# Gate projection in column groups, denominators as a 129th column, identity products at the start, and a new order in the attention

### What does this kernel compute?

```python
# layer 0, the part that the change touches
xa, ga, q, k, v, o, ip, fp = jnp.split(xn @ w_in, idx, axis=-1)   # ip, fp: 4 gate columns each
i_pre, f_pre = ip + mb_i, fp + mb_f
num = w_inter * (q @ C) + s @ v
den = w_inter * (q @ n) + jnp.sum(s, axis=-1)
h = num / jnp.maximum(jnp.abs(den), jnp.exp(-m_t))
hb = rms_norm(h, mnorm_g) * jax.nn.sigmoid(o)

# layer 1, for each of 8 heads with two halves c = 0, 1
probs = jax.nn.softmax(jnp.where(allowed, q @ k.T * scale - slopes * dist, -jnp.inf))
diff = probs[:, :, 0] - lam * probs[:, :, 1]
out = rms_norm(diff @ v, norm_g) * (1.0 - lambda_init)
h = h + out @ w_o
```

### Which lines change?

Twenty products of the identity with itself are put ahead of the first projection. The gate weights get 32 columns (8 real, 24 zero); the 8 parts of the contraction go to 4 column groups of TensorE, whose four partial sums ScalarE copies out and a second small product with `gate_sums` adds up, after q0. The copied values get a column of ones for each head, so that the product with the values yields the denominator too; the numerators now lie in four banks, two heads in each. In ATTEND, P1 goes behind T2 and S4, QA behind T4, MA behind S6 and E0.

```diff
-ATTEND = ("S0 S1 P0 A0 A1 T0 S2 V0 B0 T1 S3 V1 B1 P1 T2 S4 V2 C0 T3 S5 V3 QA C1 MA T4 S6 E0 E1 V4 TA T5 DA S7 V5 "
+ATTEND = ("S0 S1 P0 A0 A1 T0 S2 V0 B0 T1 S3 V1 B1 T2 S4 P1 V2 C0 T3 S5 V3 C1 T4 QA S6 E0 MA E1 V4 TA T5 DA S7 V5 "
           "O0 T6 O1 V6 T7 V7 O2 O3").split()
...
-    ["xa0", "xa1", "gates", "q0", "q1"]
+    ["xa0", "xa1", "gparts", "q0", "gates", "q1"]
...
-        v_n = view(6160 + 2048, TT, W)
+        v_n = view(6160 + 2048, TT, MH, P + 1)
+        w_gate = view(5136, KT, 32)
+        gate_parts = view(5392, S)
+        gate_sums = view(5648, 36)
...
-        den_ps = psum[5]
-        num_ps = psum[6:8]
+        num_ps = [bank[:, 0:2 * (P + 1)].rearrange("p (h e) -> p h e", h=2) for bank in psum[4:8]]
...
+            pe.wait_ge(ident_ready, 1)
+            for _ in range(WARM):                                   # WARM = 20
+                pe.matmul(root_ps[:, 0:P], ident[:, :], ident[:, :], start=True, stop=True)
             project_raw(0, "xa0")
...
             for k in range(KT):
-                for g in range(2):
-                    ins = pe.matmul(bank_of("gates")[32 * g:32 * g + MH, 0:S], w_gate[:, k, g * MH:(g + 1) * MH],
-                                    xT[:, k, :], start=(k == 0), stop=(k == KT - 1), skip_group_check=True)
-            full(ins, "gates")
-            project_T(1, ["q0", "q1"])
+                g = k % 4
+                ins = pe.matmul(bank_of("gparts")[32 * g:32 * g + 32, 0:S], w_gate[:, k, :], xT[:, k, :],
+                                start=(k < 4), stop=(k >= 4), skip_group_check=True)
+            full(ins, "gparts")
+            project_T(1, ["q0"])
+            wait_free(pe, "gates")
+            wait_read(pe, "gparts")
+            pe.wait_ge(sums_ready, 1)
+            full(pe.matmul(bank_of("gates")[0:36, 0:S], gate_sums, gate_parts, start=True, stop=True), "gates")
+            project_T(1, ["q1"], 1)
...
-                pe.matmul(num_ps[0][:, vh], pb[:, 0:P], v_n[:, 0, vh], start=True, stop=True)
-                pe.matmul(num_ps[1][:, vh], pb[:, P:2 * P], v_n[:, 0, vh], start=True, stop=False)
-                pe.matmul(num_ps[1][:, vh], pb[:, 2 * P:3 * P], v_n[:, 1, vh], start=False, stop=True)
-                pe.matmul(den_ps[:, hd:hd + 1], pb[:, 0:P], ones[:, 0:1], start=True, stop=True)
-                pe.matmul(den_ps[:, MH + hd:MH + hd + 1], pb[:, P:2 * P], ones[:, 0:1], start=True, stop=False)
-                pe.matmul(den_ps[:, MH + hd:MH + hd + 1], pb[:, 2 * P:3 * P], ones[:, 0:1], start=False,
+                pe.matmul(num_ps[hd // 2][:, hd % 2, :], pb[:, 0:P], v_n[:, 0, hd, :], start=True, stop=True)
+                pe.matmul(num_ps[2 + hd // 2][:, hd % 2, :], pb[:, P:2 * P], v_n[:, 0, hd, :], start=True, stop=False)
+                pe.matmul(num_ps[2 + hd // 2][:, hd % 2, :], pb[:, 2 * P:3 * P], v_n[:, 1, hd, :], start=False,
                           stop=True).then_inc(num_done, 1)
...
-            act.dma_start(w_gate[:, :, :], gate_weights)\
+            act.wait_ge(gate_zeroed, 1)
+            act.dma_start(w_gate[:, :, 0:2 * MH], gate_weights)\
...
+            def copy_gates():
+                wait_full(act, "gparts")
+                free(act.activation(gate_parts, bank_of("gparts")[:, 0:S], ACT.Copy), "gparts")
...
+            dve.memset(w_gate[:, :, 2 * MH:], 0.0).then_inc(gate_zeroed, 1)
+            dve.memset(v_n[:, :, :, P:P + 1], 1.0)
+            dve.memset(gate_sums, 0.0).then_inc(gate_zeroed, 1)
...
+            same = ident[:, :].rearrange("p (g j) -> p j g", g=4)
+            dve.tensor_reduce(gate_sums[:, 0:MH], same[:, 0:MH, :], AX.X, ALU.add)
+            dve.tensor_reduce(gate_sums[:, 32:32 + MH], same[:, MH:2 * MH, :], AX.X, ALU.add).then_inc(sums_ready, 1)
             norm_mean(0)
...
-            link(dve.tensor_copy(den, den_ps[:, 0:8]))
+            for n, bank in enumerate(num_ps):
+                ins = dve.tensor_copy(den[:, 2 * n:2 * n + 2].unsqueeze(2), bank[:, :, P:P + 1])
+            link(ins)
...
-            for t in range(TT):
-                ins = dve.tensor_tensor(yb[:, t, :, :], num_ps[t][:, :].rearrange("p (h e) -> p h e", h=MH),
-                                        den[:, t * MH:(t + 1) * MH].unsqueeze(2).broadcast_to([P, MH, P]), ALU.mult)
+            for n, bank in enumerate(num_ps):
+                ins = dve.tensor_tensor(yb[:, n // 2, n % 2 * 2:n % 2 * 2 + 2, :], bank[:, :, 0:P],
+                                        den[:, 2 * n:2 * n + 2].unsqueeze(2).broadcast_to([P, 2, P]), ALU.mult)
```

More of the change, by code:

```diff
@@ L29 @@
 CHUNK = 64
+WARM = 20
 DH = 8
@@ L272, in build @@
         top8_no = sb("top8_no", [P, TT, 8], U32)
-        w_gate = sb("w_gate", [P, KT, 2 * MH])
         w_route = sb("w_route", [P, LAYERS, KT, NG + NE])
@@ L299, in build @@
         xc_f, r_f, i_f, t1_f, ga_f = flat
-        qT, kT, v_t, so = (view(6160 + 1024 * n, WT, S) for n in range(4))
-        v_n = view(6160 + 2048, TT, W)
+        qT, kT = (view(6160 + 1024 * n, WT, S) for n in range(2))
+        v_n = view(6160 + 2048, TT, MH, P + 1)
+        so = view(9240, WT, S)
+        w_gate = view(5136, KT, 32)
+        gate_parts = view(5392, S)
+        gate_sums = view(5648, 36)
         yb = view(6160, TT, MH, P)
         sq = view(7184, TT, MH, P)
-        lrow = view(10256, 256)
+        lrow = view(10264, 256)
         wbuf = r_f[:, 0:2 * (S + P)].rearrange("p (b w) -> p b w", b=2)
@@ L388, in build @@
         half_loaded = sem("half_loaded")
+        sums_ready = sem("sums_ready")
+        gate_zeroed = sem("gate_zeroed")
         blocks_zeroed = sem("blocks_zeroed")
@@ L844, in _ @@
             pe.wait_ge(gates_loaded, 16 * GATE_LOADS)
-            wait_free(pe, "gates")
+            wait_free(pe, "gparts")
             pe.wait_ge(xT_ready, 1)
             for k in range(KT):
-                for g in range(2):
-                    ins = pe.matmul(bank_of("gates")[32 * g:32 * g + MH, 0:S], w_gate[:, k, g * MH:(g + 1) * MH],
-                                    xT[:, k, :], start=(k == 0), stop=(k == KT - 1), skip_group_check=True)
-            full(ins, "gates")
-            project_T(1, ["q0", "q1"])
+                g = k % 4
[8 more added lines that the diff above has]
+            project_T(1, ["q1"], 1)
             pe.wait_ge(ident_ready, 1)
@@ L888, in head_values @@
                 pb = pbuf[:, hd % 2, :]
-                vh = slice(hd * P, (hd + 1) * P)
-                pe.matmul(num_ps[0][:, vh], pb[:, 0:P], v_n[:, 0, vh], start=True, stop=True)
-                pe.matmul(num_ps[1][:, vh], pb[:, P:2 * P], v_n[:, 0, vh], start=True, stop=False)
-                pe.matmul(num_ps[1][:, vh], pb[:, 2 * P:3 * P], v_n[:, 1, vh], start=False, stop=True)
-                pe.matmul(den_ps[:, hd:hd + 1], pb[:, 0:P], ones[:, 0:1], start=True, stop=True)
-                pe.matmul(den_ps[:, MH + hd:MH + hd + 1], pb[:, P:2 * P], ones[:, 0:1], start=True, stop=False)
-                pe.matmul(den_ps[:, MH + hd:MH + hd + 1], pb[:, 2 * P:3 * P], ones[:, 0:1], start=False,
+                pe.matmul(num_ps[hd // 2][:, hd % 2, :], pb[:, 0:P], v_n[:, 0, hd, :], start=True, stop=True)
+                pe.matmul(num_ps[2 + hd // 2][:, hd % 2, :], pb[:, P:2 * P], v_n[:, 0, hd, :], start=True, stop=False)
+                pe.matmul(num_ps[2 + hd // 2][:, hd % 2, :], pb[:, 2 * P:3 * P], v_n[:, 1, hd, :], start=False,
                           stop=True).then_inc(num_done, 1)
@@ L1338, in _ @@
             step_done()
+            copy_gates()
             copy_fill(pair(qT, 0), "q0")
@@ L1363, in _ @@
             for t in range(TT):
-                copy_fill(v_n[:, t, :], f"v{t}")
+                wait_full(act, f"v{t}")
+                free(act.activation(v_n[:, t, :, 0:P], bank_of(f"v{t}")[:, :].rearrange("p (h e) -> p h e", h=MH),
+                                    ACT.Copy), f"v{t}")
             step_done()
@@ L1622, in _ @@
                 .then_inc(lam_abs, 1)
+            dve.wait_ge(ident_ready, 1)
+            dve.wait_ge(gate_zeroed, 2)
+            same = ident[:, :].rearrange("p (g j) -> p j g", g=4)
+            dve.tensor_reduce(gate_sums[:, 0:MH], same[:, 0:MH, :], AX.X, ALU.add)
+            dve.tensor_reduce(gate_sums[:, 32:32 + MH], same[:, MH:2 * MH, :], AX.X, ALU.add).then_inc(sums_ready, 1)
             norm_mean(0)
-            dve.wait_ge(ident_ready, 1)
             diagonal()
```

### What did one profiled run look like?

How to read it: one execution, slowest core, us unless ns; L and a number is a source line. 1 busy time by engine, 2 the same in 40 slices (tenths; PEclk the granted TensorE clock), 3 DMA queues, 4 the chain that set the end, 5 groups by cost and what they waited for, 6 DMA issues and landing times.

```text
span 1160.4 us, 13937 instructions
## 1 busy us (share of the span) xinstructions
PE 868.4 (75%) x6212; PEld 450.5 (39%) x6212; DVE 218.9 (19%) x480; ACT 125.7 (11%) x324; POOL 23.6 (2%) x38
## 2 busy tenths in 40 slices
PE   6999996966665656478999798896666767666555
PEld 5868454322121212245667445443222323232212
DVE  3743331110011000011117443200101010000001
ACT  1312010000000001001102422000000000000002
POOL 1000000100000000000003000000000000000000
PEclk9999999997888887889999999999798888897888
DMA  9962689999999999999998327999999999999995
GB/s 359 429 254 89 247 333 430 425 428 428 428 428 428 426 429 428 428 426 428 426 426 382 145 73 295 408 428 427 427 429 426 428 427 427 428 426 429 425 428 245
DMA packets 32991, 441.63 MB, mean 381 GB/s; under 512 B 5024, under 2 KB 5152, under 8 KB 6176
## 3 DMA queue, kind: packets, MB, share of 16 engines
q1 hardware_dynamic: 32624, 440.13, 90.3%
q10 hardware_dynamic: 304, 0.56, 0.1%
HBM read 439.63 MB, written 1.05 MB: 380 GB/s over the span
## 4 chain that ended last, share of the span: by engine, by line
issue 39%; PE 34%; DMA 24%; DVE 2%; ACT 1%; SPq 0%; POOLq 0%; POOL 0%; DVEq 0%
DMA ring<-in_moe_slots 23%; PE bank L825 5%; PE bank L996 5%; PE bank L920 4%; PE bank L967 3%; PE bank L1048 3%; PE bank L981 2%; PE bank L777 1%; PE bank L953 1%; PE bank L1236 1%; PE bank L1181 1%; PE bank L836 1%; PE bank L1176 1%; PE bank L1042 1%; PE bank L1192 1%
## 5 line engine op out<-in xcount | busy, mean ns | idle before, releaser
L996 PE MATMUL bank<-ring,arena 128*32 128x512 f32 x2016 | 291.0, 713 | 167.6 <-DMA ring<-in_moe_slots 156.3
L996 PEld LDWEIGHTS bank<-ring,arena 128*32 128x32 f32 x2016 | 62.0, 120 | 353.9 <-DMA ring<-in_moe_slots 212.8
L967 PE MATMUL bank<-ring,arena 128*32 128x256 f32 x1280 | 83.2, 407 | 23.3 <-DMA ring<-in_moe_slots 19.1
L1896 DVE TENSOR_TENSOR arena<-bank,cols 128x512 f32<-128x512 f32 x32 | 22.1, 692 | 332.4 <-PE bank L953 332.4
L953 PEld LDWEIGHTS bank<-arena,xs 128*128 128x128 f32 x512 | 62.0, 198 | 33.7 <-issue 33.4
L981 PE MATMUL bank<-arena 128*128 128x256 f32 x256 | 71.2, 407 | 0.0
L953 PE MATMUL bank<-arena,xs 128*128 128x128 f32 x512 | 67.6, 287 | 2.1 <-DVE arena L1909 1.2
L967 PE MATMUL bank<-ring,hx 128*32 128x256 f32 x640 | 47.4, 449 | 28.8 <-DMA ring<-in_moe_slots 27.4
L967 PEld LDWEIGHTS bank<-ring,arena 128*32 128x32 f32 x1280 | 40.6, 116 | 63.0 <-DMA ring<-in_moe_slots 25.1
L1404 ACT ACTIVATE arena<-bank 128x512 f32<-128x512 f32 x16 | 9.6, 597 | 511.4 <-PE bank L996 511.4
L825 PE MATMUL bank<-hx,ring 128*128 128x256 f32 x256 | 56.6, 380 | 0.0
(11 more groups left out here) (258 smaller groups left out, 626.1 us busy)
## 6 DMA issues: line engine op xcount, KB each, us to landing
ring<-in_moe_slots SPq DMA_DIRECT2D x186, 2048.0 KB, 40.5
ring<-in_mixer_slots SPq DMA_DIRECT2D x15, 2048.0 KB, 22.0
arena<-in_moe_slots SPq DMA_DIRECT2D x4, 2048.0 KB, 10.1
hx<-in_moe_slots SPq DMA_DIRECT2D x2, 2048.0 KB, 7.8
ring<-in_mixer_slots SPq DMA_DIRECT2D x2, 1024.0 KB, 8.8
xs<-in_x_turned SPq DMA_DIRECT2D x2, 512.0 KB, 4.7
hx<-in_x SPq DMA_DIRECT2D x2, 512.0 KB, 8.3
out<-xs SPq DMA_DIRECT2D x2, 512.0 KB, 3.1
```

The source lines that it names most:

```text
L967: ins = pe.matmul(y[e * CAP:(e + 1) * CAP, 0:QUARTER], turned[:, f, e * CAP:(e + 1) * CAP], w[:, e, f, :], start=(f == 0), stop=(f == FT - ...
L996: ins = pe.matmul(hy[half][e * CAP:(e + 1) * CAP, :], xg[buf][:, n, e * CAP:(e + 1) * CAP], slot_e(step)[:, e, half * HALF:(half + 1) * HALF],
L1896: dve.tensor_tensor(xg[buf][:, part * GH:(part + 1) * GH, :], gather_ps[part][:, :].rearrange("p (k c) -> p k c", k=GH), cols[:, at:at + G ...
```

### How fast was the old version?

| what | value |
|---|---|
| median of the timed runs | 1163.73 us |
| the profiled execution: its time, and its span | 1162.12 us, 1160.4 us |
| busy: TensorE matmul, VectorE, ScalarE | 868.4, 218.9, 125.7 us |
| chain that ended last: matmul, DMA, issue | 34%, 24%, 39% |
| identity matrix written by GpSimd (timeline) | from 2.30 us, 0.29 us |
| first matmul | 9.36 us |
| column-group matmuls of the experts, 32 columns wide, moving 256 (L967) | 83.2 us busy in 1280 instructions |
| TensorE's second mixer: L1163 (P1) ends, next TensorE piece (T2) | 647.07 us, 649.65 us |
| T4 on TensorE starts | 665.03 us |

### What was expected?

It took TensorE to bound both mixers, with loads resuming as it frees slots; 6.1 us from the first mixer and 4.1 from the second, together 10.2 from 1163.7, gave 1153.5 us, range 1150.0 to 1158.0.

### Did it help?

The edit saved 1.4% of the run time.

| | before | after |
|---|---|---|
| median of 4 runs (range) | 1163.98 (1162.05 to 1166.46) | 1147.97 (1147.04 to 1148.32) |
| span of the profiled run | 1160.4 | 1146.5 |
| busy: matmul, VectorE, ScalarE | 868.4, 218.9, 125.7 | 869.9, 219.6, 125.9 |

The ratio is 0.9864, with a 95% interval of 0.9853 to 0.9875: 16.0 us less by the medians, 14.6 to 17.1 by the interval. Forecast were 10.2 us, and a time of 1150.0 at the least. The profiled run of before, 1162.12 us, was one of its fastest, so the two traces explain 13.9 us.

A forecast was written before the change was run, and what follows sets the result against it.

The forecast's parts named there:

- identity products: Start of the first mixer: run until the weights land at about 9.4 us, so the first projection starts fast; gain 2.3 us.
- gates in column groups: First mixer: gates costing 3.55 us become sixteen instructions of about 1.1 us plus a summing product of 0.43; gain 2.0 us.
- denominators as a column: First mixer: three denominator products, 0.56 us a head, replaced by a 129th column costing almost nothing; gain 2.2 us.
- 1024 pieces of 32 bytes: First mixer: gate weights land in smaller pieces than before while the first slot loads; 0.4 us taken off.
- Second mixer, first wait: With T2 ahead of P1, the third head's difference no longer waits for the last q part's addition; gain about 2.5 us.
- Second mixer, second wait: First-half squares (2.05 us) and their mean (0.2) move from between the exponentials and T4's difference to behind; gain 2.3 us.
- The allowance for new waits, 0.7 us: Second mixer: 0.7 us taken off the gains for new waits, leaving a sum of 4.1 us.

The follow-up runs named there:

- E1: Not a run: an entry of TensorE's list in ATTEND, in the second mixer, directly ahead of the output projection; no kernel or measured time bears this name.

### Why was the prediction wrong: right cause, second mixer undersized by half?

**Main cause.** TensorE was the bottleneck of both mixers, and the loads, which bound the rest, pause there until slots come free. The new kernel is faster because TensorE gets through the first mixer 6.2 us sooner and through the second 8.6 us sooner, and the lead reaches the end (0.7 us is lost between the mixers; it is 14.05 us where the output projection of the second mixer starts and 13.9 in the span). With the attention's list of entries alone put back, the kernel took 1156.54 us instead of 1147.97: the order is worth 8.6 us by the medians (8.0 by the profiled runs, 9.9 by the ratios to the kernel before). The rest of the change is worth 6.9 by the medians (that kernel against 1163.4 before), 5.9 by the ratio. The forecast said 6.1 for the first mixer and 4.1 for the second; direction and path held, the size of the second did not.

**First mixer: the sum was right, its terms less so.** That the sum came out is in part luck: between the two traces the identity products brought 0.6 and the gates 0.2 less than forecast, and a cost of 0.4 that did not come and a denominator term 0.4 larger made up for it.

| term | forecast | measured |
|---|---|---|
| identity products | 2.3 | 1.7 between the two traces; 2.2 against the kernel without them |
| gates in column groups | 2.0 | 1.8 |
| denominators as a column | 2.2 | 2.6 |
| 1024 pieces of 32 bytes | -0.4 | 0 |
| sum | 6.1 | 6.2 at the turning of the heads |

The identity products were said to end at about 9.4 us, as the weights land; ten at 0.43 us and ten at 0.22 from 2.6 us on would end at 9.1. They ended at 10.06 us, 0.7 after the landing (9.36 before, 9.34 without the products), since more than half of them ran slowly (20 took 7.42 us where 4.4 would be 0.22 each). The gates' 16 narrow instructions took 1.00 us, 0.0625 each, where a full-width one moving as many columns takes 6.91/32 = 0.216, that is 3.5 times as long. The Trainium skill, page "TensorEngine Tiling (Array Packing)", section "Performance Considerations", gives a column tiling of 4 for 32 columns; the factor of 3.5 in this trace comes near it. The summing product took 0.55 us, and the two q products around it 7.10 each where both together had taken 14.01, which leaves 1.8 of the gates' 2.0. The denominators brought their 0.56 us a head and a little more, as the next projection took 6.91 instead of 7.01 us.

**Second mixer, first wait: right.** The forecast was that with the last part of the q projection (P1) placed behind the turning of the third head (T2), TensorE's standing still of 2.6 us would go, and bring about 2.5. The lead grew by 2.69 us over this place. With P1 alone put back, the wait of 2.59 us returned, and the kernel took 1151.86 us, 3.9 more than the new one.

**Second mixer, second wait: the step that failed.** The forecast took the squares of the first four heads (2.05 us) and their mean (0.2) out of the path to the turning of the fifth head (T4), and counted 2.3 us. But VectorE works through its list in order. It stood for 3.97 us at the mean (MA), and behind it in the list was the difference for T4, whose own input, the fifth head's exponentials, was ready at 655.4. For the mean to go, ScalarE had to do the exponentials of the sixth head (S5, 1.86 us, from 659.12) and then the squares. So the wait held the sixth head's exponentials as well as the squares, and TensorE's idle time ahead of T4 was 4.09 us; the lead grew by 4.2 there, not by 2.3. The wait was in the profile of the kernel before, as the gap from the end of TensorE's previous entry, about 660.9, to T4 at 665.03. With the squares back in their old place and only the mean moved behind T4, T4 had no wait at all; this kernel took 1149.76 us, 1.8 over the new one, and paid 1.40 us later, where TensorE waited for a copy that ScalarE makes behind the squares. The change goes best with both moved.

**A term that was missing: the pace after a wait.** In the kernel before, with TensorE idle for 4.09 us, the six microseconds behind the stop ran at a granted clock of 0.61 and 0.82, and the three entries behind T4 (S6, E0 and E1) took 9.6 us instead of 7.9. Removing the waits removed these 1.7 us too. With the old order, and both waits filled with products of the identity, the granted clock was 1.00 throughout the second mixer, and its output projection started 1.72 us sooner with T2 and T4 nearly unmoved; the time was 1155.29 us against 1156.54, a difference that the scatter of the times does not settle. With only the second wait filled nothing was won (1156.83): the slow stretch then stood behind the first. The forecast had priced a slow pace after standing still at the start of the kernel, and left it out here. The Trainium skill, page "TensorE: Matmul & The Clock Gate", section "What's actually happening", states that the window in which TensorE's activity is watched is free-running and does not start anew with the kernel. That the slow stretch stood behind either wait in profiled runs whose entries were the same up to there, and that a first projection without products ahead of it took 9.30 us in one kernel and 9.87 in another, agrees with it.

**The allowance for new waits, 0.7 us, was not needed.** No new wait of TensorE appeared where the order was changed. The misses of the second mixer in us: 1.9 for the second wait (4.2 against 2.3), 1.7 for the pace, 0.7 for the allowance and 0.2 for the first wait make the 4.5 between 4.1 and 8.6.

**What stays open.** The medians differ by 16.0 us, the two traces by 13.9. The other 2.1 come from which executions were profiled: that of the kernel before took 1.9 us less than its median, that of the kernel after 0.25 more. What the column groups and the extra column are worth is read from the chain; no run takes out either alone. Between the mixers 0.7 us of lead was lost; an early entry of the second mixer (P0) starts at 619.2 to 620.5 us in six kernels with the same first mixer and the identity products, so a difference of this size is within what the profiled runs scatter. No run here says where in the load-bound stretch it arises.

### What carries over to other kernels?

An engine that works through a list in order waits at the first entry that is not ready, for everything behind it. To price the removal of a wait, take the whole idle time of the bottleneck up to the entry that it resumes with, not the duration of the instruction that seems to be in the way, and then see which input comes last once that entry is gone.

A stop of TensorE can cost more than its length (2.59 us cost another 1.67 here): look at the granted clock of the stretch behind it, and count the removal of several short stops together, as one that remains may keep the whole penalty.

What a mixer saves on TensorE is won at the end if the load stream pauses at that place, which the traffic by slices shows at a glance.

### What did the runs show of the hardware that was not expected?

- A stop of TensorE of 2.59 us in the second mixer was followed by a slow stretch in two profiled runs (granted clock 0.67 and 0.76, or 0.69 and 0.74) and by none in two others, in which the stretch came behind the stop of 4.09 us. There was never more than one such stretch in a second mixer, and its price was nearly the same each time, 1.65 to 1.67 us by the rows of the entries in it. The four profiled kernels whose longest stop there was 1.45 us had none.
- At the very start the granted clock reads 1.00 in the profile although the first projection ran slowly (9.30 and 9.87 us against 6.91). There the durations tell more than that column.
- 1024 pieces of 32 bytes beside the first megabytes of weights did not visibly move the landing of the first slot (9.34 us against 9.36 with 128 pieces of 256 bytes).
